# A three-layer model on one core: another order of the state-space stage's work and of sparse attention's inputs

**Profiler page.** The page is one execution under the profiler, slowest core; times in us unless marked ns, Lnnn a source line. Parts: engine busy times, 40 slices in busy tenths (PEclk is TensorE's granted clock), DMA queues, the critical chain, the costliest instruction groups (busy, mean ns, idle before and its releaser), DMA issues.

```text
span 1967.8 us, 26418 instructions
## 1 busy us (share of the span) xinstructions
PE 1880.7 (96%) x9544; PEld 1528.2 (78%) x9544; DVE 776.5 (39%) x1401; ACT 809.0 (41%) x1181; POOL 862.2 (44%) x425
## 2 busy tenths in 40 slices
PE   4779999999999998999999999999998999999997
PEld 3778788888887786578888888877885878888886
DVE  8962232222015899716222200456466052222103
ACT  4663343443124433835444421446337254444211
POOL 6744254444434343844434444434333434444441
PEclk8999999999999999999999999999998999999998
DMA  2042233233232122012232332332320323222331
GB/s 106 24 147 97 71 114 99 87 105 96 96 96 88 63 96 77 1 60 91 96 96 93 99 97 96 102 96 82 126 71 1 97 75 107 94 98 86 106 96 43
DMA packets 51816, 170.77 MB, mean 87 GB/s; under 512 B 6688, under 2 KB 11552, under 8 KB 51232
## 3 DMA queue, kind: packets, MB, share of 16 engines
q1 hardware_dynamic: 50304, 164.96, 26.2%
q10 hardware_dynamic: 1440, 4.83, 0.6%
HBM read 165.32 MB, written 2.10 MB: 85 GB/s over the span
## 4 chain that ended last, share of the span: by engine, by line
PE 82%; DVE 11%; DVEq 3%; ACT 1%; issue 1%; DMA 1%; SPq 0%; ACTq 0%
PE ps L229 24%; PE ps L231 23%; PE ps L230 23%; PE ps L1195 2%; PE ps L1204 1%; DVE score L1724 1%; PE ps L1212 1%; PE ps L1468 1%; PE ps L1470 1%; PE ps L1469 1%; DVE h_lo L1117 1%; DVE top L1720 1%; DVE xT L1040 1%; DMA s_gains<-in_s_gain 1%; DVE hsum L1673 0%
## 5 line engine op out<-in xcount | busy, mean ns | idle before, releaser
L219 POOL TENSOR_TENSOR w_lo<-raw,w_hi 128x1024 fp32r<-128x1024 f32 x296 | 713.0, 2416 | 988.9 <-ACT w_hi L212 988.7
L229 PE MATMUL ps<-h_hi,w_hi 128*128 128x512 f32 (+1 forms) x1456 | 572.3, 393 | 4.3 <-DVE xT L928 2.3
L231 PE MATMUL ps<-h_hi,w_lo 128*128 128x512 f32 (+1 forms) x1456 | 568.8, 391 | 0.0
L230 PE MATMUL ps<-h_lo,w_hi 128*128 128x512 f32 (+1 forms) x1456 | 568.4, 390 | 0.0
L212 ACT ACTIVATE w_hi<-raw 128x1024 fp32r<-128x1024 f32 x296 | 311.7, 1057 | 508.6 <-PE ps L231 449.2
L229 PEld LDWEIGHTS ps<-h_hi,w_hi 128*128 128x128 f32 (+1 forms) x1456 | 273.1, 188 | 64.2 <-issue 4.2
L231 PEld LDWEIGHTS ps<-h_hi,w_lo 128*128 128x128 f32 (+1 forms) x1456 | 272.9, 187 | 58.6
L230 PEld LDWEIGHTS ps<-h_lo,w_hi 128*128 128x128 f32 (+1 forms) x1456 | 273.3, 188 | 57.8 <-issue 0.5
L229 PE MATMUL ps<-hid_hi,w_hi 128*128 (+1 forms) x528 | 205.6, 389 | 0.0
L230 PE MATMUL ps<-hid_lo,w_hi 128*128 (+1 forms) x528 | 205.6, 389 | 0.0
L231 PE MATMUL ps<-hid_hi,w_lo 128*128 (+1 forms) x528 | 205.6, 389 | 0.0
(11 more groups left out here) (360 smaller groups left out, 2084.8 us busy)
## 6 DMA issues: line engine op xcount, KB each, us to landing
raw<-in_w_gu SPq DMA_DIRECT2D x132, 512.0 KB, 3.5
raw<-in_w_down SPq DMA_DIRECT2D x66, 512.0 KB, 3.5
raw<-in_w_mix SPq DMA_DIRECT2D x33, 512.0 KB, 3.5
raw<-in_w_dsa SPq DMA_DIRECT2D x29, 512.0 KB, 3.5
raw<-in_w_glu SPq DMA_DIRECT2D x16, 512.0 KB, 4.3
raw<-in_w_out SPq DMA_DIRECT2D x12, 512.0 KB, 3.5
raw<-in_w_o SPq DMA_DIRECT2D x8, 512.0 KB, 3.5
s_x<-in_xs SPq DMA_DIRECT2D x1, 2048.0 KB, 11.8
```

The costliest lines, as they stand in the source:

```text
L219: pool.tensor_tensor(w_lo[slot][:], raw[slot][:], w_hi[slot][:].bitcast(F32), ALU.subtract)\
L229: pe.matmul(o, wh, ah, start=start, stop=False)
L230: pe.matmul(o, wh, al, start=False, stop=False)
L231: return pe.matmul(o, wl, ah, start=False, stop=stop)
```

**Starting point.**

| what | us |
|---|---|
| median of 3 runs (1967.15 to 1971.89) | 1969.07 |
| profiled execution / its span | 1969.64 / 1967.8 |
| TensorE, VectorE, ScalarE, GpSimd busy | 1880.7, 776.5, 809.0, 862.2 |
| mean granted TensorE clock (share of full) | 0.984 |
| window 32 to 139: TensorE, VectorE, GpSimd busy of 107 | 78.54, 89.86, 73.70 |
| window 770 to 782: TensorE, VectorE busy of 12; clock | 6.65, 10.91; 0.90 |
| window 782 to 790: TensorE, VectorE busy of 8; clock | 6.08, 7.20; 0.71 |
| TensorE's wait in the first logits (L1195) for VectorE's masks | 4.6 |

**Task.**

```python
def s5_mixer(u, ...):                 # 64 groups of 16 channels, 64 complex states each
    bu = einsum('blgh,gph->blgp', u_groups, b_bar)
    states = associative_scan(a_bar * s + bu)      # over the tokens
    y = real(einsum('blgp,ghp->blgh', states, c)) + d_skip * u
    val, gate = split(gelu(y) @ w_glu)
    return val * sigmoid(gate)

def dsa_mixer(h, ...):                # 16 heads of 64, 8 index heads
    q, k, v, qi, ki, wi = split(h @ w_in)
    q, k = rope(rmsnorm(q, q_gain)), rope(rmsnorm(k, k_gain))
    score = einsum(relu(rope(qi) . rope(rmsnorm(ki))), wi)      # causal
    sel = top_k(score, 128)
    return softmax(q . k over sel) @ v @ w_o
```

**Modification.** State-space: ScalarE does the GELU of the last step first, and copies this step's outputs between the half-angle and the decay; GpSimd multiplies the later steps' input matrices by the norm weights, which VectorE did in one operation before; TensorE gets six matmuls without use in the first step. Sparse attention: index queries are transposed one k-tile earlier, index logits come two earlier, two top-k rounds move ahead of Q0's rotation; the query norm is left out of the tiles and goes into the mask as a scale per row and head; the first four logits stand inside the last projection, and values are signalled tile by tile. The gated phases wait for one earlier pair first, for the second later.

```diff
 # GpSimd, state-space
+            def weigh(e):
+                cols = slice(e * QG * GH, (e + 1) * QG * GH)
+                pool.wait_ge(S["bc_landed"], 16 * 2)
+                pool.tensor_tensor(braw[:, :, cols], braw[:, :, cols], bc(gains[:, cols], 1, 2), ALU.mult)
             def step(e, p, use):
                 inputs(e + 1)
                 angles(e + 1, 1 - p)
                 states_out(e, p)
+                if e + 2 < NQ:
+                    weigh(e + 2)
 # ScalarE, state-space: angles() calls between() after half_ready, before decay
             def step(e, p, use):
+                gelu(e - 1, 1 - p)
                 matrices_out(e + 1, 1 - p, use + 1 if p else use)
-                gelu(e - 1, 1 - p)
-                angles(e + 1, 1 - p)
+                angles(e + 1, 1 - p, between=lambda: outputs(e))
                 inputs_out(e + 1, 1 - p)
-                outputs(e)
 # VectorE, state-space, begin
                 token_roots()
-                weigh(2 * QG, G)
 # TensorE, state-space, begin
                 inputs(e, p)
+                for _ in range(6):
+                    pe.matmul(ps[:, Y_BANK, :], ident, cst[:, 0:T], start=True, stop=True)
                 matrices(e + 1)
 # gated phases
-            pe.wait_ge(ph.pair_done, ph.before + 2)
+            pe.wait_ge(ph.pair_done, ph.before + 1)
...
+            pe.wait_ge(ph.pair_done, ph.before + 2)
             pair(1, None, (0,))
 # sparse attention, TensorE during Q0
-                if kt == 3:
+                if kt == 2:
                     transposes(QI)
-                if kt == 4:
                     pe.wait_ge(A["ki_ready"], 1)
...
-                if kt == 5:
+                if kt == 3:
                     pe.wait_ge(A["tr_evac"], 5)
-                if kt >= 5:
-                    index_logits(IH * (kt - 5), IH)
+                if 3 <= kt < 6:
+                    index_logits(IH * (kt - 3), IH)
...
-            proj(V1)
-            pe.wait_ge(A["val_ready"], 1)
-            attn_tensor(pe, att1, banks_free=(A["val_ready"], 2))
+            def first_logits(kt):
+                if kt == 5:
+                    pe.wait_ge(A["val_ready"], TB)
+                    attn_logits(pe, att1, 0, range(4))
+            proj(V1, after_kt=first_logits)
+            pe.wait_ge(A["val_ready"], TB + 1)
+            attn_tensor(pe, att1, before_turns=lambda: pe.wait_ge(A["val_ready"], 2 * TB))
 # ScalarE: order of weight splits and ReLUs
             tr_out(QI)
-            split(UNITS[Q0][2])
             act.wait_ge(A["tr_ready"], turned_before(Q0))
             act.activation(kiT[:], ps[:, 4 * HALF[QI], :], ACT.Copy).then_inc(A["tr_evac"], 1)
             relus(0)
-            split(UNITS[Q0][3])
+            split(UNITS[Q0][2])
             relus(IH)
             relus(2 * IH)
+            split(UNITS[Q0][3])
 # VectorE: query norm into the mask's scale
+                if g in (Q0, Q1):
+                    first = 8 * TB * (g == Q1)
+                    o = q_scale[:, first:first + 8 * TB].rearrange("p (h b) -> p b h", b=TB)
+                    dve.scalar_tensor_tensor(o, by, -(HD ** -0.5), bc(tok_rstd[:], 2, 8), ALU.mult, ALU.mult)
+                    return
...
-                                             in1=a.mask(tb, h), scale=-(HD ** -0.5), scalar=3e38, op0=ALU.add, op1=ALU.min,
+                                             in1=a.mask(tb, h), scale=a.scale(n), scalar=3e38, op0=ALU.add, op1=ALU.min,
 # VectorE: order of the rounds
-            for g in (Q0, Q1, K0, K1):
+            dve.drain()
+            select(2)
+            for g, rounds in ((Q0, 2), (Q1, 1), (K0, 2), (K1, TOPK // 8 - 7)):
                 cosines(g)
                 head_sums(g)
                 sines(g)
                 head_norm(g)
-                if g != K1:
-                    select(2)
-            select(TOPK // 8 - 6)
+                select(rounds)
```

More of the change, by code:

```diff
@@ L446, in s5_scalar, with angles @@
             act.activation(rstd5[:], sumsq[:], ACT.Sqrt, bias=eps, scale=1.0 / D).then_inc(S["std"], 1)
-            def angles(e, p):
+            def angles(e, p, between=None):
                 act.wait_ge(S["rot_done"], e + 1)
@@ L457, in angles @@
                 act.activation(cos_t[p][:], cos_t[p][:], ACT.Copy, scale=-2.0, bias=1.0).then_inc(S["half_ready"], 1)
+                if between is not None:
+                    between()
                 act.activation(decay[p][:, :, 1:NC].rearrange("p (r g) c -> p r g c", r=2),
@@ L1141, in build, with __init__ @@
         class Attention:
-            def __init__(self, name, heads, qT, kT, val, mask, pr, pt, nmax, den, hi, lo):
-                self.heads, self.qT, self.kT, self.val, self.mask = heads, qT, kT, val, mask
+            def __init__(self, name, heads, qT, kT, val, mask, scale, pr, pt, nmax, den, hi, lo):
+                self.heads, self.qT, self.kT, self.val, self.mask, self.scale = heads, qT, kT, val, mask, scale
                 self.pairs = heads // 2
@@ L1181, in probs, with attn_logits, attn_tensor @@
                 return self.pr[(2 * j + s) % PR_BUFS]
-        def attn_tensor(pe, a, banks_free=None, before_turns=None):
-            def logits(j, these):
[L1186 to L1196, removed]
+        def attn_logits(pe, a, j, these):
+            for n in these:
+                s, tb = LOGITS[n]
+                rows = slice(HD * s, HD * (s + 1))
+                bank, c = L_AT[s, tb]
+                if j:
+                    pe.wait_ge(a.masked, 8 * (j - 1) + BANK_READ[bank])
+                if (s, tb) == (1, 1):
+                    pe.wait_ge(a.L_ready, 8 * j + LOGITS.index((0, 1)) + 1)
+                keys = (tb + 1) * P
+                pe.matmul(ps[:, bank, c:c + keys], a.qT[rows, j, tb * P:(tb + 1) * P], a.kT[rows, j, 0:keys],
+                          start=True, stop=True).then_inc(a.L_ready, 1)
+        def attn_tensor(pe, a, before_turns=None):
+            def logits(j, these):
+                attn_logits(pe, a, j, these)
             def turn(j, k):
@@ L1226, in values @@
                 last.then_inc(a.pv_done, 1)
-            logits(0, range(4))
-            if banks_free is not None:
-                pe.wait_ge(*banks_free)
             logits(0, range(4, 8))
@@ L1400, in build @@
         kisum, kistd, kitmp = (dsabuf(n, [TB]) for n in ("kisum", "kistd", "kitmp"))
+        q_scale = dsabuf("q_scale", [TB * NH])
         nmax = dsabuf("nmax", [TB * NH])
         den = dsabuf("den", [TB * NH])
-        top8 = dsabuf("top8", [3, 8])
+        top8 = at("top8", [3, 8], SCR)
         pr = [at(f"pr{n}", [N_P], raw_off + 4 * N_P * n) for n in range(PR_BUFS)]
@@ L1413, in build @@
         att1 = Attention("att1", NH, qT, kT, val,
-                         lambda tb, h: const("causal") if tb == 0 else score[tb][:, 0:(tb + 1) * P], pr, pt, nmax, den, h_hi, h_lo)
+                         lambda tb, h: const("causal") if tb == 0 else score[tb][:, 0:(tb + 1) * P],
+                         lambda n: q_scale[:, n:n + 1], pr, pt, nmax, den, h_hi, h_lo)
         QI, REM, Q0, Q1, K0, K1, V0, V1 = range(8)
@@ L1583, in values_out @@
                 for tb in range(TB):
-                    last = act.activation(val[:, tb, half * GROUP:(half + 1) * GROUP], ps[:, 4 * HALF[g] + tb, :], ACT.Copy,
-                                          scale=factor(tb))
-                last.then_inc(A["val_ready"], 1)
+                    act.activation(val[:, tb, half * GROUP:(half + 1) * GROUP], ps[:, 4 * HALF[g] + tb, :], ACT.Copy,
+                                   scale=factor(tb)).then_inc(A["val_ready"], 1)
             split(0, 1, 2)
@@ L1668, in sines @@
                 dve.tensor_tensor(x[:, :, 0:HH], x[:, :, 0:HH], z[:, :, HH:HD], ALU.subtract)
-                return dve.tensor_tensor(x[:, :, HH:HD], x[:, :, HH:HD], z[:, :, 0:HH], ALU.add)
+                last = dve.tensor_tensor(x[:, :, HH:HD], x[:, :, HH:HD], z[:, :, 0:HH], ALU.add)
+                if g not in (K0, K1):
+                    last.then_inc(A["roped"], 1)
             def head_sums(g):
@@ L1704, in dsa_vector @@
             dve.drain()
-            sines(QI).then_inc(A["roped"], 1)
+            sines(QI)
             for n in range(3 * IH):
@@ L1811, in build @@
             "y_std", "y_done", "yT_ready", "l_hi")}
-        att2 = Attention("att2", AH, q2T, k2T, v2, lambda tb, h: abias[:, h, (TB - 1 - tb) * P:T], pr2, pt2, nmax2, den2, mix_hi, mix_lo)
+        att2 = Attention("att2", AH, q2T, k2T, v2, lambda tb, h: abias[:, h, (TB - 1 - tb) * P:T],
+                         lambda n: -(HD ** -0.5), pr2, pt2, nmax2, den2, mix_hi, mix_lo)
         n_mix = FIRST["mix"]
@@ L1973, in ssd_read @@
                 pe.wait_ge(M["lru_done"], 1)
+            attn_logits(pe, att2, 0, range(4))
             attn_tensor(pe, att2, before_turns=ssd_read)
```

**Estimate beforehand.** VectorE was taken to bind the state-space stage; in sparse attention VectorE's selection ends last, then the last projection binds, with TensorE binding beyond. 1969 - 7.5 (sparse attention) + 2.5 (state-space) = 1964 us, between 1955 and 1972.

**Outcome.** Run time stayed within half a per cent, down by 0.42%.

The changed kernel takes 1962.06 us, median of 7 runs (1959.78 to 1962.97), against 1969.54 us of the kernel before in 7 runs beside them (1966.5 to 1975.81): ratio 0.9958, 95% interval 0.9941 to 0.9974. It is faster, by 7.5 us between the medians (0.4%), and its runs lie closer together: 3.2 us from lowest to highest instead of 9.3.

What follows compares the result with a forecast made beforehand.

Steps and rivals of the forecast that it cites:

- 2.5 us of loss for the state-space stage: State-space stage: about 5 us lost to GpSimd's output tables beside VectorE's input tables, against 2.5 us saved.
- Selection would end some 10 us earlier: Sparse attention: VectorE's selection ends near 771 us, through scores about 5 us earlier and two head norms of 2.29 us removed.
- about 7.5 us gained: Sparse attention: the first transposes start near 781.5 us instead of 789.08 us.
- the last projection would bind next: Sparse attention: after the earlier selection, TensorE's last projection binds, ending near 773 us.
- The four logits inside the projection: Sparse attention: the first four logits inside the last projection add about 1 us; a 1.5 us wait for the ReLUs goes.
- 8.5 us (773 to 781.5): Sparse attention: remaining masks, exponentials and scalings stand between the last projection's end and the first transposes.
- Two such operations in each of six steps cost about 5 us: State-space: GpSimd's output tables run beside VectorE's input tables and stretch them, as when L640 took 1.63 instead of 1.22 us.
- Half-angles do come earlier: State-space: half-angles get ready some 3 us earlier, letting GpSimd's output tables run beside VectorE's input tables.
- waits of 0.3 to 0.6 us: State-space: the GELU order removes these waits of VectorE's low part; the norm weights remove 0.4 us.
- the six matmuls without use act on an engine that isn't last there: State-space: these fillers warm TensorE, which is not last there; no gain was given a number.

**Why the prediction came out near, and which of its steps failed.**

**The total.** The forecast was 1964 us, between 1955 and 1972, and faster; measured were 1962.06 us, 7.5 us less than before. But the total was the sum of one gain, sized too large, one loss that didn't come, and a gain that was left out: 7.5 us forecast for sparse attention against 5.2 in the traces, 2.5 us of loss for the state-space stage against a gain of 1.7, nothing for the stretch between them against 2.2. That the total came so near is in part luck, as these errors offset each other.

**The main cause.** It is the order of sparse attention's work, 5.1 of the 9.1 us between the two profiled executions. With its new order the stage took 254.9 to 255.8 us in three executions, with the old one 259.9 to 262.4 in four. Counted from the start of its projections, the index scores start 5.45 us earlier (640.50 - 591.97 = 48.5 us before, 631.18 - 588.10 = 43.1 after), VectorE's selection of the 128 largest ends 6.0 us earlier (189.3 and 183.2 us), and the first transposes of the attention itself, which let TensorE go on, come 5.2 us earlier (197.1 and 191.9 us). With this part alone the kernel took 1963.24 us against 1969.57 (ratio 0.9981, 0.9966 to 0.9996), and the first transposes came at the same 191.9 us. The other two parts, the state-space stage and the gated phases' waits, brought a gain of like size together, 1966.92 us against 1970.53 (ratio 0.9979, 0.9970 to 0.9988).

Which piece of sparse attention's new order gains how much is shown in part. In the changed kernel with the query norm back on the tiles the time was 1970.0 us: TensorE then waited 5.82 us for the normalised Q0, the first transposes came at 199.9 us, and the gain was gone. With the first four logits behind the last projection instead of inside it the time was 1958.9 us, so their place inside gains nothing. The earlier index scores and the two rounds moved ahead were not run alone.

**"Selection would end some 10 us earlier" and "about 7.5 us gained": right in kind, too large.** The prediction added the earlier scores (5 us) and two norm operations of 2.29 us that VectorE no longer does. The selection came only 6.0 us earlier, and what is missing was lost beside GpSimd's splits of weights (the operation that makes a weight's low part). The last eight scores took 8.84 instead of 6.75 us, as one of them met a split (2.40 us from 648.95 us on) and took 2.85 us instead of 0.75. Behind the scores the small operations of the norms (128x32 elements, 0.2 us each by themselves) took 14.1 us in all instead of 11.2: six of them met a split and lasted 1.1 to 2.3 us, where four did before. In the changed kernel's timeline:

```profile
670.41 1.14 DVE L237 TENSOR_TENSOR htmp<-hstd 128x32 f32<-128x32 f32 x1
671.62 2.27 DVE L239 TENSOR_TENSOR htmp<-htmp,hsum 128x32 f32<-128x32 f32 x1
673.98 0.18 DVE L241 TENSOR_SCALAR htmp<-htmp 128x32 f32<-128x32 f32 x1
```

The splits beside them ended at 671.50 and 673.85 us, 0.05 us ahead of the ends of the first two.

That the last projection would bind next was right, but nearly a tie: it ends at 770.09 us, the selection at 771.34, and the path goes on over ScalarE's 2.42 us for the values, 1.28 us of table load and 4.48 us of exponentials, not over VectorE's masks. On this path two terms of the forecast were too small. The four logits inside the projection were to cost about 1 us and cost 1.9 (its end at 182.0 us instead of 180.0 with the logits behind it). From the end of the projection to the first transposes the forecast had 8.5 us (773 to 781.5), and it took 9.9 (770.09 to 780.02). Together these are the 2.3 us between 7.5 and 5.2.

**"Two such operations in each of six steps cost about 5 us": wrong.** The prediction let GpSimd's output tables stretch VectorE's input tables, so that the state-space stage would lose 2.5 us. It became shorter, 137.1 to 137.7 us in five executions of the new order against 139.1, 142.7 and 146.5 in three of the old. The three input-table operations of VectorE took 29.4 us instead of 28.4 over seven steps, about 1 us more and not 5. Half-angles do come earlier, but what GpSimd does first with them are its angle operations, and where these fall beside VectorE's tables it is GpSimd that stretches: the last of the three angle operations took 7.8 us in six steps instead of 4.4, all three together 21.9 instead of 20.4. Where output tables met an input table, it depended on who had begun: 1.25 us for VectorE's operation when it was first, 1.63 when GpSimd was.

**What the new order of the first stage is worth: underrated.** The prediction saw waits of 0.3 to 0.6 us in one trace; the longest there, 1.06 us, was left out. The old order makes VectorE wait for the GELU behind ScalarE's evacuation of TensorE's matrices, so that every stretch of slow clock on TensorE ahead of it can reach VectorE: 1.9, 6.5 and 9.2 us of such waits in three executions. Less these waits the three stages of the old order would be 137.2, 136.2 and 137.3 us by an estimate, about what the new order takes. In the new order there is no such wait, also in a step whose matmuls took 3.46 us at half clock. The prediction also said that the six matmuls without use act on an engine that isn't last there. In the chain of waits of the kernel before TensorE is last from 38.59 to 50.45 us, at half clock in the first part (granted clock 0.50 from 39 to 43 us); in the changed kernel the clock was 1.00 there and the chain ran along VectorE. No run separates these matmuls from the GELU's order. In the times the part shows as a smaller spread: from fastest to slowest run 1.9 to 6.8 us in five kernels with the new first stage, 9.3 to 10.3 in three with the old (5 to 12 runs each against 7 to 26). A lower median by this part alone isn't shown (1970.06 us against 1969.57).

**The gated phases' wait: a term that was left out.** The prediction put no number on it. Behind the gated unit TensorE's idle time went from 2.30 to 1.78 us and the fall of the clock to 0.50 with it; from the gated unit to the projections it is 450.7 us, in all five executions with the new wait, instead of 452.9, with 451.2 to 452.9 in three with the old. With this wait alone the median stayed (1971.08 us against 1969.57), with the state-space part alone too (1970.06); with both the kernel took 1966.92 us against 1970.53, 3.6 us less. Gains of 1.5 to 2.5 us by each would fit all three intervals; how the 3.6 us divide stays open.

**What to carry to other kernels.**

When a selection on one engine ends after the projections of another, try its rounds in the gap ahead of the first group, but count the deadline of each group that the other engine still needs: here, with the norm back on the tiles behind the moved rounds, TensorE stalled and the first transposes came 8.0 us later. Put work that another engine waits for ahead of work that hangs on an engine with a changing clock: here this took away waits of 1.9 to 9.2 us. Ask what a small operation will run beside: operations of 0.2 us lasted up to 2.3 us beside another engine's split. Before judging small parts by single spans, cut the traces into stages: a stage with the same work differed by 3.3 us here.

**What the runs showed of the hardware.**

An idle of TensorE of 2.30 us at the same place was followed by half clock in two of three executions (before, and state-space alone: 452.9 and 452.8 us to the projections) and not in the third (sparse attention alone: 451.2 us); after 1.78 or 1.79 us the clock stayed at 1.00 in all five. Between the executions with the fall and the one without it this stretch differs by 1.6 us, three times the 0.5 us that the shorter idle itself saves.

The mask with a scale per row instead of a constant took 0.75 us for 512 elements instead of 0.69, and 0.35 instead of 0.28 for 128: 0.06 to 0.07 us an operation, off the path ahead of the first transposes here.
